# A first stage rebuilt: modulation vectors in column quarters, a ring of fifteen weight places, tokens loaded feature-major

## The diff under test

All 64 units of `w_ada0` are now multiplied unsplit, in pairs of units: four weight tiles go to the four column quarters of TensorE's array (output partitions 0, 32, 64 and 96), each with a stationary operand of 32 columns. `sel_col` has ones on all quarters, so the matmuls of `ada0_finish` add them up. The units go through fifteen places. The tokens come from a feature-major input (`tokens`, laid out on the host), on the same queue between the units; squares are summed on VectorE from PSUM, the roots are spread by a ones matmul, and nothing is transposed. The weights of chunk `C_L0` have places of their own, are loaded between the units, and twelve of its sixteen tiles are projected between the pairs. `x0_rows` and `w_first` lie over tiles that are used later. The start of the next chunk's loads, and of the tables' (`load_tables`), moves with them. The core of the diff (left out: declarations, and numbers that follow from `C_L0` becoming 0):

```diff
-X_AFTER = (2, 10, 16, 22)
-FEED_AT = (34, 44, 54)
-SPLIT = [u for u in range(N_ADA0) if u % 2 == 0]
-PLAIN = [u for u in range(N_ADA0) if u not in SPLIT]
-PLAIN_CHUNK = len(PLAIN) // 8
-
-C_L0 = 2 * len(SPLIT) // KT
+N_PAIRS = N_ADA0 // 2
+
+
+COLUMNS_AFTER = {4 * m + (5 if m > 0 else 7): m for m in range(7)}
+PROJECT_AFTER = {8 * b + 11 + x: 4 * b + x for b in range(3) for x in range(4)}
+
+C_L0 = 0
 C_P0 = C_L0 + 3
 C_O0 = C_P0 + 8
...
-W_UNIT_AFTER = {63: (0, 1), 64: (2, 3, 4, 5, 6, 7)}
+W_UNIT_AFTER = {16 * b + 7 + 4 * x: (2 * b + x,) for b in range(4) for x in range(2)}
 FIRST = [x for u in range(N_ADA0) for x in [("ada", u)] + [("w", j) for j in W_UNIT_AFTER.get(u + 1, ())]]
-ADA_B = [u for u in range(60) if u % 6 in (1, 3)]
-FIRST_A = [x for x in FIRST if x[0] == "w" or x[1] not in ADA_B]
-ADA_AT = {u: n for n, (kind, u) in enumerate(FIRST_A) if kind == "ada"}
-W_AT = [FIRST_A.index(("w", j)) for j in range(8)]
+RING0 = 15
+TOKENS_BEFORE = [2, 5, 9, 13]
...
-        spare = [at[:, :].rearrange("p (k n) -> p k n", n=NC) for at in (ws_t, tables)]
-
-        def ada0_buffer(u):
-
-            return spare[ADA_B.index(u) % 2] if u in ADA_B else w_raw[:, ADA_AT[u] % RAW, :, :]
+        def pair_of_tiles(at):
+            return at.rearrange("p (k n) -> p k n", n=NC)
+
+        ring0 = ([pair_of_tiles(work[:, n * 2 * NC:(n + 1) * 2 * NC]) for n in range(4)]
+                 + [w_raw[:, i, :, :] for i in range(RAW)]
+                 + [ada_raw[:, 2 * n:2 * n + 2, :] for n in range(2)]
+                 + [pair_of_tiles(tables[:, :]), pair_of_tiles(ws_t[:, :])]
+                 + [stage[:, 2 * n:2 * n + 2, :] for n in range(2)]
+                 + [pair_of_tiles(work[:, 8 * NC:10 * NC])])
...
-                    sp.wait_ge(w_lo_ready, c * KT + (2 * i + 2 - 2 * RAW))
+                    if isinstance(c, int) and c == C_L0 + 1 and i < RAW:
+                        sp.wait_ge(ada0_taken, N_ADA0 - RING0 + i + 1)
+                    else:
+                        sp.wait_ge(w_lo_ready, c * KT + (2 * i + 2 - 2 * RAW))
                     sp.sem_inc(raw_taken, 1)
                     sp.dma_start(w_raw[:, i % RAW, :, :], unit(name, i)[:, :, bass.ds(col, NC)]).then_inc(
                         w_landed[i % RAW], 16)
+                    if isinstance(c, int) and c == C_L0 + 1 and i == 1:
+                        load_tables()
...
             for n, (kind, u) in enumerate(FIRST):
-                if kind == "ada" and u in ADA_B:
-                    b = ADA_B.index(u)
-                    if b >= 2:
-                        sp.wait_ge(ada0_taken, PLAIN.index(ADA_B[b - 2]) + 1)
+                if n in TOKENS_BEFORE:
+                    x = TOKENS_BEFORE.index(n)
+                    sp.dma_start(x0_rows[:, 4 * x:4 * x + 4, :].rearrange("p k t -> p (k t)"),
+                                 a["tokens"][:, x * 4 * NTOK:(x + 1) * 4 * NTOK]).then_inc(x0_in[x], 16)
+                if kind == "ada":
+                    if u >= RING0:
+                        sp.wait_ge(ada0_taken, u - RING0 + 1)
                         sp.sem_inc(raw_taken, 1)
-                    dst, landed = spare[b % 2], spare_landed[b % 2]
-                else:
...
+                    dst, landed = ring0[u % RING0], ada0_landed[u % RING0]
                     m, i = u // UNITS, u % UNITS
                     name, col = "w_ada0", (m // 2 + m % 2 * 4) * NC
                 else:
+                    dst, landed = w_first[:, 2 * u:2 * u + 2, :], w_first_in[u]
                     name, i, col = "w_in0", u, 4096
...
-        def w_at(c, kt):
+        def w_from(c, kt):
 
             if isinstance(c, int) and c == C_L0:
-                return W_AT[kt // 2] % RAW
-            return kt // 2 % RAW
+                return w_first[:, kt, :]
+            return w_raw[:, kt // 2 % RAW, kt % 2, :]
...
-            def ada0_unit(u):
-
-                m = u // UNITS
-                if u % UNITS == 0 and m >= 2:
+            def square_sums():
+
+                pe.wait_ge(squares_summed, 1)
+                for t in range(TT):
+                    last = nc.tensor.matmul(ps[:, MOD_ROWS[0], 16 + t:17 + t], third[:, t * P:(t + 1) * P], ones[:, 0:1],
+                                            start=True, stop=True)
+                last.then_inc(sums_ready, 1)
+
+            def spread_roots():
+
+                pe.wait_ge(roots_ready, 1)
+                for c0, c1 in ((0, TS * P), (TS * P, NTOK)):
+                    last = nc.tensor.matmul(root_wide[:, c0:c1], ones, third[:, c0:c1], start=True, stop=True)
+                last.then_inc(roots_wide, 1)
+
+            def ada0_pair(i):
+
+                m = i // 4
+                if i % 4 == 0 and m >= 2:
...
-                if u in PLAIN:
+                for u in (2 * i, 2 * i + 1):
                     wait_ada0_landed(pe, u)
...
-                    last.then_inc(ada0_taken, 1)
+                for j in range(4):
+                    kt = i % 4 * 4 + j
+                    last = nc.tensor.matmul(ps[32 * j:32 * j + 32, ADA0_ROW + m % 2, :], oT[:, 2 * kt:2 * kt + 32],
+                                            ring0[(2 * i + j // 2) % RING0][:, j % 2, :], start=(i % 4 == 0), stop=(i % 4 == 3))
+                    if j % 2 == 1:
+                        last.then_inc(ada0_taken, 1)
 
...
-                for x in range(4):
-                    beside.setdefault(FEED_AT[b] + 2 * x, []).append(("turn", 4 * b + x))
-            beside.setdefault(63, []).append(("turn", 12))
-
+            pe.wait_ge(consts_in, 16)
...
-                    if (kind, x) == ("finish", 0):
-                        pe.wait_ge(setup_in, 16 * N_SETUP)
-                    if kind == "finish":
-                        ada0_finish(x)
-                    else:
-                        feed_turn(0, x)
+            for i in range(N_PAIRS):
+                ada0_pair(i)
+                if i == 2:
+                    square_sums()
+                if i == 4:
+                    spread_roots()
+                if i + 1 in COLUMNS_AFTER:
+                    ada0_finish(COLUMNS_AFTER[i + 1])
+                if i + 1 in PROJECT_AFTER:
+                    project_tile(C_L0, 0, PROJECT_AFTER[i + 1], F=0)
...
-            def square_block(b):
-
-                act.wait_ge(x0_in[b], 32)
-                for t in range(TT):
-                    act.drain()
-                    nc.scalar.activation(junk, block_tile(0, b, t), ACT.Square,
-                                         accum_out=ssq[:, b * TT + t:b * TT + t + 1]).then_inc(sq_done, 1)
...
+            def square_x(kt):
+
+                if kt % 4 == 0:
+                    act.wait_ge(x0_in[kt // 4], 16)
+                if kt >= 2:
+                    act.wait_ge(square_taken, kt - 1)
+                nc.scalar.activation(x_square[kt % 2], x0_rows[:, kt, :], ACT.Square).then_inc(sq_done, 1)
+
+            act.sem_inc(sq_done, 4 * TT - KT)
+            for kt in range(KT):
+                square_x(kt)
+            act.wait_ge(roots_wide, 1)
+            nc.scalar.copy(third[:, :], root_wide).then_inc(roots_copied, 1)
+            act.wait_ge(setup_dve, 2)
+            nc.scalar.activation(small[:, 10:12], small[:, 8:10], ACT.Exp).then_inc(setup_act, 1)
+            for b in range(4):
+                for kt in range(4 * b, 4 * b + 4):
+                    split_hi(C_L0, kt)
+                for kt in range(4 * b, 4 * b + 4):
+                    feed_hi(0, kt)
...
 
                 dve.drain()
-                dve.wait_ge(turn_ready, 16 * F + k + 1)
+                if F > 0:
+                    dve.wait_ge(turn_ready, 16 * F + (k - 15))
                 for cond, (c0, c1) in enumerate(((0, TS * P), (TS * P, NTOK))):
-                    nc.vector.tensor_scalar(h5[:, c0:c1], turned[:, c0:c1],
+                    nc.vector.tensor_scalar(h5[:, c0:c1], turned[:, c0:c1] if F > 0 else x0_rows[:, k, c0:c1],
                                             modcol[F // 2][:, 16 + k, cond:cond + 1],
...
+            def add_square(kt):
+
+                dve.drain()
+                dve.wait_ge(sq_done, 4 * TT - KT + kt + 1)
+                x = x_square[kt % 2]
+                if kt == 0:
+                    last = nc.vector.tensor_copy(third[:, :], x)
+                else:
+                    last = nc.vector.tensor_tensor(third[:, :], third[:, :], x, ALU.add)
+                last.then_inc(square_taken, 1)
+                if kt == KT - 1:
+                    dve.drain().then_inc(squares_summed, 1)
+
+            def x0_roots():
+
+                dve.wait_ge(sums_ready, 1)
+                nc.vector.tensor_scalar(small[:, 65:65 + TT], ps[:, MOD_ROWS[0], 16:16 + TT], 1.0 / D, EPS, ALU.mult, ALU.add)
+                dve.drain()
+                rsqrt(dve, small[:, 65:65 + TT], rstd[:, :], small[:, 70:70 + TT])
+                nc.vector.tensor_tensor(third[:, :].rearrange("p (t q) -> p t q", t=TT),
+                                        ident.unsqueeze(1).to_broadcast([P, TT, P]),
```

(171 more changed lines are left out.)

50 lines of the change are left out of this document (10 added, 40 removed).

## The computation

```python
def ada_modulate(x, cond, w_ada, b_ada, norm_g):
    mod = jax.nn.silu(cond) @ w_ada + b_ada
    ...
    shift, scale, gate = jnp.split(mod[:, None, :], 3, axis=-1)
    h = rms_norm(x, norm_g) * (1 + scale) + shift
    return h, gate

def mixer_ab(h, w_in, w_s, b_s, q_g, k_g, w_out, pos, ctx_k, ctx_v):
    b_, t = h.shape[0], h.shape[1]
    z = h @ w_in
    ...
```

## The kernel as it stood

| | us |
|---|---|
| median of three runs (2597.52 to 2599.24) | 2597.75 |
| profiled execution, its own time | 2598.29 |
| its span on the core | 2596.7 |
| TensorE busy in the span | 2483.9 (96%) |
| VectorE busy | 1675.3 (65%) |
| ScalarE busy | 946.4 (36%) |

### Its profile

The page is one execution under the profiler, slowest core; times in us unless marked ns, Lnnn a source line. Parts: engine busy times, 40 slices in busy tenths (PEclk is TensorE's granted clock), DMA queues, the critical chain, the costliest instruction groups (busy, mean ns, idle before and its releaser), DMA issues.

```text
span 2596.7 us, 37502 instructions
## 1 busy us (share of the span) xinstructions
PE 2483.9 (96%) x11884; PEld 2006.9 (77%) x11884; DVE 1675.3 (65%) x3021; ACT 946.4 (36%) x2183; POOL 411.2 (16%) x473
## 2 busy tenths in 40 slices
PE   7899999999999999999999999999999999999996
PEld 3468888887777878887888787778778888887885
DVE  3745777777888556677536665666566666654776
ACT  4322233333233222222234444444454444432223
POOL 0000221122222010000021212222222212101000
PEclk9989999999999999999999999999999999999998
DMA  9745544545544375554432333232333333347566
GB/s 336 242 127 174 173 152 158 171 157 169 185 152 136 132 265 192 198 178 139 158 123 86 103 97 98 85 100 93 99 103 100 108 101 106 95 146 250 183 200 225
DMA packets 167000, 395.50 MB, mean 152 GB/s; under 512 B 15120, under 2 KB 15760, under 8 KB 162384
## 3 DMA queue, kind: packets, MB, share of 16 engines
q1 hardware_dynamic: 135104, 254.32, 30.6%
q0 software_dynamic: 31760, 139.48, 15.5%
HBM read 332.93 MB, written 63.18 MB: 153 GB/s over the span
## 4 chain that ended last, share of the span: by engine, by line
PE 69%; DVE 13%; ACT 5%; DVEq 5%; issue 4%; DMA 3%; ACTq 0%; POOLq 0%; POOL 0%; SPq 0%
PE ps L625 55%; PE ps L532 3%; PE ps L523 3%; PE ps L510 2%; DVE w_lo L1343 2%; DVE small L1228 2%; DMA w_raw<-in_w_ada_dram 1%; DVEq L1453 1%; PE ps L612 1%; ACT w_hi L930 1%; PE ps L641 1%; DVE wT_lo L1219 1%; DVEq L1226 1%; DVE work L1466 1%; ACT q_low_hi L843 1%
## 5 line engine op out<-in xcount | busy, mean ns | idle before, releaser
L625 PE MATMUL ps<-w_hi,hT_hi 128*128 128x512 f32 x2760 | 1120.9, 406 | 15.7 <-DVE stage L1360 8.4
L625 PE MATMUL ps<-w_hi,hT_lo 128*128 128x512 f32 x2760 | 1083.7, 393 | 0.0
L625 PE MATMUL ps<-w_lo,hT_hi 128*128 128x512 f32 x2760 | 1079.7, 391 | 0.0
L1343 DVE TENSOR_TENSOR w_lo<-w_raw,w_hi 128x512 fp32r<-128x512 f32 x560 | 413.1, 739 | 342.6 <-ACT w_hi L930 333.6
L625 PEld LDWEIGHTS ps<-w_hi,hT_lo 128*128 128x128 f32 x2760 | 519.6, 188 | 113.7
L625 PEld LDWEIGHTS ps<-w_hi,hT_hi 128*128 128x128 f32 x2760 | 522.3, 189 | 107.8 <-issue 12.4
L625 PEld LDWEIGHTS ps<-w_lo,hT_hi 128*128 128x128 f32 x2760 | 522.1, 189 | 88.0 <-issue 1.4
L930 ACT CAST w_hi<-w_raw 128x512 fp32r<-128x512 f32 x560 | 345.3, 619 | 474.1 <-PE ps L625 460.2
L1373 DVE SCALAR_TENSOR_TENSOR ada_sum<-w_raw,cond,ada_sum 128x512 f32<-128x512 f32 x480 | 366.2, 804 | 30.6 <-issue 7.6
L1228 DVE TENSOR_REDUCE small<-ps 128x1 f32<-128x640 f32 (+1 forms) x200 | 143.7, 718 | 58.5 <-PE ps L523 42.7
L857 ACT ACTIVATE work<-ps,small 128x640 f32<-128x640 f32 (+1 forms) x120 | 85.3, 711 | 246.5 <-DVE small L1228 246.5
(11 more groups left out here) (210 smaller groups left out, 2508.5 us busy)
## 6 DMA issues: line engine op xcount, KB each, us to landing
w_raw<-in_w_in_dram SPq DMA_DIRECT2D x216, 512.0 KB, 3.8
w_raw<-in_w_ada_dram SPq DMA_DIRECT2D x256, 256.0 KB, 3.0
z<-stage POOLq DMA_DIRECT2D x27, 1280.0 KB, 5.2
w_raw<-in_w_out_dram SPq DMA_DIRECT2D x64, 512.0 KB, 4.3
work<-z POOLq DMA_DIRECT2D x72, 320.0 KB, 3.8
w_raw<-in_w_ada_dram SPq DMA_DIRECT2D x44, 512.0 KB, 6.0
work<-o POOLq DMA_DIRECT2D x8, 1280.0 KB, 7.1
x<-stage POOLq DMA_DIRECT2D x7, 1280.0 KB, 7.5
```

The source lines that it names most:

```text
L625: last = nc.tensor.matmul(ps[:, t, :], x[:, kt, t * P:(t + 1) * P], w[:, kt % RING, :], start=(kt == 0 and i == 0), stop=(kt == KT - 1 and ...
L1343: nc.vector.tensor_tensor(w_lo[:, kt % RING, :], w_raw[:, w_at(c, kt), kt % 2, :], w_hi[:, kt % RING, :].bitcast(F32), ALU.subtract).then_ ...
```

## Timing with the edit

New time over old: 0.986, so faster.

The median is 2562.52 us (2557.57 to 2565.64) against 2598.49 us for the kernel before: a ratio of 0.986, 95% interval 0.9843 to 0.9877. The forecast was 2531 us, and its range ended at 2556 us. The profiled execution took 2565.64 us, the longest of the four.

A forecast was written before the change was run, and what follows sets the result against it. The first stage bounds: late places hold the loads, then VectorE's chain. Loads 123 us, start 2, last row and columns 0.7 and 1.9, features 13, last tile 3.5 to 6 give 145 against 212; hence 2531 us, range 2518 to 2556.

The forecast's parts named there:

- the forecast of 67 us: First stage: chunk C_L0 ends at 145 us instead of near 212 us, a gain of 67 us.
- That the kernel gets faster, and through the end of the first chunk: Whole kernel: what the first stage gives up comes off the end; chance 0.94 of faster by over 0.2%.
- That four column quarters run beside each other: Modulation matmuls on TensorE: the gain needs the quarters side by side; in series 128 matmuls are 110 us.
- the price of a plain matmul: Modulation matmuls on TensorE: one plain matmul takes 0.86 us, read as 3.43 us over 4.
- The loads: First stage: with fifteen places the loads run at 355 GB/s and take 123 us, plus 2 us of start.
- four rounds of norm, splits and features of about 22 us each: VectorE in the first stage: after squares and roots until about 47 us, four such rounds reach 135 us.
- the twelve tiles fit between the pairs: TensorE in the first stage: twelve projected tiles of C_L0 fit between the pairs of modulation units.
- The forecast's own VectorE path: First stage: token squares and roots until about 47 us, four rounds to 135 us, plus the last tile.
- the last tile: End of the first stage: the last projected tile adds 3.5 to 6 us.

## Looking back

### Why the forecast of 67 us came out as 36

**The main cause.** In the kernel after, twelve of the sixteen tiles of the first projection chunk run inside the first stage, and that is the gain. It is no more because the stage itself did not get shorter. (A tile here is 15 matmuls on one of the 16 weight tiles of a chunk.) Before, TensorE began the chunk at 153.4 us with sixteen tiles to do. After, it began the last four at 157.7 us. Twelve tiles at 3.46 us are 41.5 us, less 4.3 us for the later start makes 37.2 us, and the chunk's end moved by 38.6 us, from 212.4 to 173.8 us. The room for the twelve tiles comes from the column quarters. With the quarters alone undone, a pair of modulation units took 3.43 us of TensorE instead of 0.90, TensorE was busy for 146 of the 150 us from 50 to 200 us, and the kernel took 2605.09 us, 0.38% more than the kernel before.

**That the kernel gets faster, and through the end of the first chunk: right.** The same group of sixteen small matmuls, well behind the stage, stood at 395.85 us before and at 358.05 us after, 37.8 us earlier, and the whole kernel gained 36 us. TensorE does stay nearly fed from the chunk's end on, busy for 2308 of 2390 us.

**That four column quarters run beside each other: right, but the price of a plain matmul came from a wrong reading and was right by luck.** The forecast took a plain matmul as 0.86 us, 3.43 us over four. Those four records were two matmuls, at half the clock:

```profile
148.00:152.00 4.00, 3.23 (x7) 1.13 (x5) 1.20 (x2) 0.00 (x0) 0.00 (x0) 0.50 0.79 249
```

The granted clock is the third number from the end, 0.50. The two errors cancel, and 0.86 us is the price at full clock: with the quarters undone four plain matmuls take 3.43 us. Three pairs in column quarters, four matmuls each, take 2.71 us, so 0.90 us a pair, a factor of 3.8. The Trainium skill, in the page "TensorEngine Tiling (Array Packing)", section "Theoretical Speedup", gives up to 4 times for dimensions up to 32. The trace agrees. The same page of the Trainium skill, under "Key Properties", says that changing the tiling mode drains the engine. A single pair between two projected tiles took 1.00 us here against 0.90 in a run of three, which fits; no run takes this apart.

**The loads: wrong, and it mattered little.** The forecast let the last load land at 125 us and the stage end 20 us behind it. The loads ran at 358 GB/s in the first 60 us (355 was assumed) and at 381 to 390 GB/s from 40 to 79 us. Then they stopped for places (34 GB/s from 82 to 85 us), as the pairs that free them stood behind TensorE's waits and slow tiles. They were through by 133 us, 40 us before the chunk's end. With eight places instead of fifteen the kernel had the same ratio to the kernel before, 0.9859 against 0.986. With the tokens moved ahead in the queue, at the same bytes, it came to 0.9826.

**The failed step: "four rounds of norm, splits and features of about 22 us each".** A round is what VectorE does for four feature tiles: it scales the tokens (the norm), takes one row of modulation sums, splits four weight tiles, takes a second row and makes the features. The first round took 21.6 us (52.8 to 74.5 us), the next two 29.1 and 31.1 us. The last took 23.0 us from its norm at 134.6 us to its first features at 157.6 us, where the first had taken 13.9.

The forecast set 22 us of VectorE beside TensorE's work and said only that the twelve tiles fit between the pairs. They fit the stage as a whole, but not a round of 22 us. A round's four tiles, eight pairs and two finishes (the matmuls that turn a row into columns) are 23.6 us of TensorE even at full clock, as they take in a kernel with matmuls of zeros added in TensorE's waits. In the second and third round TensorE was busy for 26.0 and 27.7 us, and VectorE for only 13.7.

Nor do the two engines run side by side; each waits for the other in its order. VectorE's splits need places in a ring of four that only projected tiles free, and its second row needs pairs that stand behind those tiles on TensorE. TensorE's first finish needs VectorE's row, and its first tile of a block needs VectorE's features. Before the features of the second round VectorE stood still for 10.2 us for this.

With 12 of the 15 matmuls of each of the twelve tiles left out, and every wait kept, the rounds took 25.5 and 25.2 us, the last four tiles began at 140.9 us instead of 157.7 us and the ratio fell to 0.9825: the tiles were on the path. The rounds did not fall to 22 us, though TensorE was then busy for only 16 to 17 us of each. With the tiles only moved ahead of the finish that waits for VectorE, the rounds still took 28 us and the last four tiles began 8.4 us sooner, because then one row of TensorE work, 24.7 us long, stood between the first features of one round and the second row of the next.

**Smaller terms.** The first round began at 52.8 us, not 47. The last tokens had landed at 38.5 us, the last squares were summed at 42.9 us, and sums, roots and their spreading took 9.9 us more. The end was mis-sized too: the forecast let one projected tile follow the last features (which came near 165.3 us, three times 2.55 us after the first at 157.64), but four tiles at 16.1 us follow the first ones. The forecast's own VectorE path, four rounds from 47 us and one tile, ends at 140 us. From there the miss adds up: 6 us of start, 16 us in rounds 1 to 3 (81.8 against 66), and 12 us in the last round and its tiles (39.2 from norm to chunk's end against 27), 174 us.

**The clock.** The forecast kept 3.5 to 6 us for the last tile. In fact every block had one slow tile (5.1 to 6.4 us against 3.6), after TensorE had waited for VectorE. With matmuls of zeros in those waits the tiles took 3.44 to 3.63 us, and the next chunk ended 5.9 us sooner in the trace. The rounds stayed at 30.3 and 29.1 us all the same. The kernel's time did not show a gain clearly (ratio 0.9857, 0.983 to 0.9884).

**What stays open.** How the excess of the rounds divides between the ring of four, the row behind the pairs and TensorE's own work; no run changed the ring. Also, how much of an earlier end of the stage reaches the kernel's time. With the tokens ahead in the queue the last four tiles began 16.4 us sooner, and by the ratios the kernel gained about 9 us. Profiled executions scatter by 8.5 us behind the stage (2198.8 to 2207.3 us from the group named above to the end), which is too much to settle it.

### What to carry to other kernels

Before setting two engines side by side, add up what each has to do in one round, and look for what each waits for in the other's order. Here a round held 13.7 us of VectorE's work and 23.6 us of TensorE's, and took 29 to 31 us. A shallow ring of split operands, or a row behind a tile, turns a sum of "fits between" into one chain. To see it before building, follow one full round through both engines' program orders. A deeper ring for the loads bought nothing here, as the consumer's waits set the pace. Starting the chain 11.6 us earlier (the tokens first in the queue) did bring time.

### What the hardware showed that was not expected

A float32 matmul that is not split stands in the trace as two records, each of about 0.43 us start to start for 512 columns at full clock; counts of such groups have to be halved before a duration is divided by them.

TensorE's clock fell to 1.2 GHz (granted 0.50) after waits that seem short. It stood idle for 1.9 us from 76.4 to 78.2 us, and from about 80.5 to 83.6 us matmuls took 0.63 us and not 0.39, though it had been busy again for over 2 us by then. In the next two rounds it stood idle for 2.1 and 2.4 us before the same finish. The tiles behind these waits took 1.5 to 2.8 us longer than 3.6 us. The Trainium skill, in the page "TensorE: Matmul & The Clock Gate", section "What's actually happening", has the array at 1.2 GHz when idle and at 2.4 GHz when busy. The trace agrees on the levels: the granted clock sits at 0.50 and 1.00, with stretches that mix them.
